# Two mixers in one kernel: block 1 projects groups 4 and 5 first, from the weights that block 0 left

## The chip, the cores and the metric

The kernel runs on one core of one Trainium2 chip. The metric is the device time in microseconds (us) from start to end of one execution. Three runs of the kernel before were timed, and one more execution was profiled. Engines are named as in the profile: PE is TensorE (PEld its weight loads), DVE is VectorE, ACT is ScalarE, POOL is GpSimd, SP is SyncE, which here only issues DMAs.

## The reference

Two layers of a sequence model, one after the other, on 2048 tokens of width 1024, all in float32. The change touches only the mixers of the first layer:

```python
mod = (c_act @ w_ada[l] + b_ada[l])[:, None, :]
sh1, sc1, ga1, sh2, sc2, ga2 = jnp.split(mod, 6, axis=-1)
h = rmsnorm(x, ln1_pre[l]) * (1.0 + sc1) + sh1
proj = h @ w_in[l]
q_a, k_a, v_a, q_h, f_h, i_h, g_h = jnp.split(proj, offsets, axis=-1)
attn = rmsnorm(swa_sink_alibi(q_a, k_a, v_a, attn_sinks[l]), attn_out_norm[l])
hg = hgrn2(q_h, f_h, i_h, lb_all[l])
hg = rmsnorm(hg, hgrn_out_norm[l].reshape(HGRN_HEADS, HGRN_VAL_DIM)).reshape(B, T, HGRN_WIDTH)
hg = hg * jax.nn.silu(g_h)
mix = jnp.concatenate([attn, hg], axis=-1) @ w_out[l]
x = x + ga1 * rmsnorm(mix, ln1_post[l])
```

One projection of width 2816 (`w_in`) feeds two mixers: a sliding-window attention (q_a, k_a, v_a) and a gated linear recurrence (q_h, f_h, i_h, g_h). Their outputs meet in `w_out`, a gated residual follows, and then a router with 32 experts. The six vectors sh1 to ga2 come from one product of a single row with `w_ada` (1024 x 6144, 24 MB). The second layer (chunked attention, a sparse attention with top-k, a merge) comes after and is not touched.

## The kernel before

The program is a row of stages; the first, `stage_front`, holds both mixers, the residual and the router. It takes the 2048 tokens in 16 blocks of 128 and is software-pipelined: in step s, from -1 up, block p = s + 1 is projected, block m = s is mixed, block t = s - 1 goes through `w_out`, the residual and the router. Each engine has its own list of work, written out by hand, and takes it strictly in order; semaphores tie the engines together.

**The projection.** `w_in` does not fit beside the rest, so each block loads it again, in six pieces (`PW`): group 0 is q_a, group 1 k_a and v_a (1 MB), and groups 2 to 5 are q_h, f_h, i_h, g_h. All but group 1 are 2 MB. There are two slots in `win`; group q goes to slot q % 2. SP loads in the order of the groups (`load_win`, L326), and waits ahead of a piece until PE has done the group that lay in the slot. Group 0 comes as 8 transfers of 256 KB, one a head (L336), since its columns are put in another order; the others come in one transfer each (L338). PE computes a group in `project` (L464): it waits for the piece and for `hT`, the block's normalized and transposed input, which DVE writes in `evacuate_h` (L972).

**The modulation.** `w_ada` comes in 24 pieces of 1 MB through four buffers (`load_ada`, L340). Pieces 0 to 7 are summed before the pipeline starts. Pieces 8 to 19 are summed on DVE, one column block each, by `ada(0)` to `ada(11)`: one instruction at L152 and seven at L154. A buffer is loaded again when its sum is done (`acc_ready`). PE's `modulation()` (L609), the first work of step 1, waits for `ada(11)`. The load of `w_out` (L376) does too. `ada_end`, on DVE, waits for `modulation()`.

**The ring.** Four PSUM banks are handed out in the order of `ring_order` (L194): a user of a bank waits for the reader of the fourth job before it.

**Step 0** projects block 1, mixes block 0, and sums pieces 12 to 19. It is the step that the change rewrites. On PE it runs: `xt(1)` (transposes of the input, L461), scores of the first head pair (`qk`, L495), the transposes of its probabilities (`tp`, L507), `qk` of the second pair, `project(1, 0)`, `tp`, `qk`, `turn_keys` (L533), `project(1, 1)`, `intra` (L540), `pv` (L518), `kv` (L551), `tp`, `qk`, `project(1, 2)`, `tp`, `project(1, 3)`, `pv`, `hgrn_out`, `turn_values`, `project(1, 4)`, `project(1, 5)`. Then step 1 starts with `modulation()`, `turn_mix` (L575), `xt(2)`, `qk`, `gate_rows` (L634), and `out_product` (L584), which is the first to need `w_out`.

On DVE it runs: `evacuate_h(1)`, `rowmax` of the first pair (L1030), `ada(4)`, `ada(5)`, `rowmax`, `ada(6)`, `ada(7)`, `rowmax`, `keys_turned`, `causal` (L1077), `update` (the recurrent state, L1086, behind `kv`), `rowmax`, `mean1`, `ada(8)`, `ada(9)`, `silu_q(1)`, `forget(1)` (L995), `ada(10)`, `ada(11)`, the end of the attention, `copy_i(1)`, `mixed(0)`, `cumulate(1)`, `silu_g(1)`. ACT computes the exponentials of the scores, the sigmoids of groups 2, 3 and 5 (`sig_q`, `sig_f`, `sig_g`) and the logarithm of `forget`'s result; each change between these functions is a load of a table (ACT_TABLE_LOAD).

Of the kernel before, what the change touches and what calls it, by code (L numbers as in the profile page):

```python
# [171 lines left out]
def stage_front(nc, g):  # L172
# [20 lines left out]
    def ring_order(s):  # L193
        p, m, t = parts(s)  # L194
        order = []
        if s == NB - 1:
            return [("mt0", t), ("mt1", t), ("w0", t), ("te", m), ("in", m), ("kv0", m), ("kv1", m), ("kv2", m), ("kv3", m), ("w1", t), ("oh", m)]
        if s == NB:
            return [("w0", t), ("ht0", t - 1), ("ht1", t - 1), ("w1", t), ("ht0", t), ("ht1", t), ("rt", t)]
        order += [("md", 0)] * (s == GATES_AT)  # L200
        order += [("md", 1)] * (s == LAST_GATE_AT)
        order += [("mt0", t), ("mt1", t)] * (t is not None)
        order += [("xt0", p), ("xt1", p)] * (p is not None)
        order += [("gr0", 0), ("gr1", 0)] * (s == GATES_AT)
        order += [("w0", t), ("w1", t)] * (t is not None)
        order += [("g0", p)] * (p is not None)
        order += [("gr0", 1), ("gr1", 1)] * (s == LAST_GATE_AT)
        order += [("te", m)] * (m is not None)
        order += [("g1", p)] * (p is not None)
        order += [("in", m)] * (m is not None)  # L210
        order += [("kv0", m), ("kv1", m), ("kv2", m), ("kv3", m)] * (m is not None)
        order += [("g2", p)] * (p is not None)
        order += [("g3", p)] * (p is not None)
        order += [("ht0", t), ("ht1", t)] * (t is not None)
        order += [("oh", m)] * (m is not None)
        order += [("g4", p)] * (p is not None)
        order += [("g5", p)] * (p is not None)
        order += [("rt", t)] * (t is not None)
        return order
# [6 lines left out]
    with ExitStack() as x:  # L226
# [96 lines left out]
        with nc.Block() as block:  # L323
            @block.sync
            def _(sp):
                def load_win(b, q):  # L326
                    c0, c1 = PW[q]
                    if q >= 2:
                        sp.wait_ge(done[f"g{q - 2}"], b + 1)
                    elif b:  # L330
                        sp.wait_ge(done[f"g{q + 4}"], b)
                    if q == 0:

                        for h in range(AH):
                            to = h % PAIRS * P + h // PAIRS * HD
                            sp.dma_start(win[:, 0, :, to:to + HD], wi[:, :, h * HD:(h + 1) * HD]).then_inc(win_loaded[0], 16)  # L336
                    else:
                        sp.dma_start(win[:, q % 2, :, 0:c1 - c0], wi[:, :, c0:c1]).then_inc(win_loaded[q % 2], 16)  # L338
# [14 lines left out]
                for s in STEPS:  # L353
# [10 lines left out]
                    for q in range(6):  # L364
                        if q == 3 and 1 <= s <= PIECES - LATER:
                            sp.wait_ge(late_ready, s)
                        load_win(p, q)
                        if q == 1 and 1 <= s <= PIECES - LATER:
                            n = LATER + s - 1
                            sp.dma_start(wl, wad[:, :, n * 256:(n + 1) * 256]).then_inc(late_loaded, 16)  # L370
                        for n in range(ahead, min(LATER, ahead + (2 if s == 0 else 1 if q >= 2 else 0))) if s <= 0 else ():
                            load_ada(n)
                            ahead = n + 1
# [66 lines left out]
            def _(pe):  # L440
# [22 lines left out]

                def project(b, q):  # L464
                    to = take(f"g{q}", b)
                    pe.wait_ge(win_loaded[q % 2], 16 * ((3 * b + q // 2 + 1) if q % 2 else ((AH + 2) * b + q // 2 + AH)))
# [189 lines left out]
                for s in STEPS[:-2]:  # L656
# [16 lines left out]
                    if t is not None:  # L673
                        out_product(t, 0)
                        out_product(t, 1)
                    if m is not None:
                        tp(m, 0)
                        qk(m, 1)
# [20 lines left out]
                    if p is not None:  # L699
                        project(p, 3)  # L700
# [7 lines left out]
                    if p is not None:  # L708
# [37 lines left out]
            def _(act):  # L746
# [41 lines left out]
                def sig_q(b):  # L788
                    act.wait_ge(done["g2"], b + 1)
                    if b:  # L790
                        act.wait_ge(read["g5"], b)
# [10 lines left out]
                def sig_g(b):  # L802
                    act.wait_ge(done["g5"], b + 1)
                    act.wait_ge(read["g2"], b + 1)
# [91 lines left out]
                for s in STEPS[:-2]:  # L896
# [6 lines left out]
                    if m is not None:  # L903
                        probsT(m, 0)
                        probs(m, 1)
                    if p is not None:
# [21 lines left out]
                    if p is not None:  # L928
                        sig_f(p)
                    if m is not None:  # L930
                        copy_values(m)
                        attention_end(m)
                        square_h(m)
                    if p is not None:
                        log_f(p)
                        sig_g(p)
# [23 lines left out]
            def _(v):  # L960
# [11 lines left out]
                def evacuate_h(b):  # L972
                    v.wait_ge(done["xt"], b + 1)
                    if b:
                        v.wait_ge(done["g5"], b)
                    for k in range(KD):
# [5 lines left out]
                def silu_q(b):  # L982
                    v.wait_ge(sigmoids, 2 * b + 1)
# [31 lines left out]
                def silu_g(b):  # L1015
                    v.wait_ge(sigmoids, 2 * b + 2)
# [227 lines left out]
                for s in STEPS[:-2]:  # L1244
# [25 lines left out]
                    if s == 0:  # L1270
                        ada(6)
# [26 lines left out]
                    if p is not None:  # L1298
# [13 lines left out]
                    if p is not None:  # L1312
                        copy_i(p)
                    if m is not None:
                        mixed(m)
                    if p is not None:
                        cumulate(p)
                        silu_g(p)
# [2074 lines left out]
```

## Time and profile before

| | |
|---|---|
| median of 3 runs | 4260.94 us (4257.38 to 4262.87) |
| the profiled execution | 4260.3 us, of which the span of the trace is 4258.5 us |
| mean granted clock of PE | 0.982 |
| busy share of the span | PE 96%, PEld 68%, DVE 58%, ACT 43%, POOL 25% |
| DMA over the whole span | 705.17 MB, mean 166 GB/s |
| the stretch in question | from 100 to 200 us, in the front stage |

The profile shows one execution. A timeline row gives the start of a group of like instructions, its length, its engine, its line, what it writes and reads, the count, and in brackets how long the engine sat idle before it and what ended that. A group's length includes short waits inside it. The granted clock (PEclk) is a share of TensorE's full 2.4 GHz: 1.00 is 2.4 GHz and 0.50 is 1.2 GHz. A row on a stretch counts the busy time of each engine in it, and gives the DMA share and the GB/s. SP rows (SPq) are the issues of DMAs: their length is how long SP was held by them, not how long the transfer took.

### The profile page before, as it was taken

What the parts mean: (1) busy time and instruction counts of PE and PEld (TensorE: products, weight loads), DVE (VectorE), ACT (ScalarE), POOL (GpSimd) and SP (SyncE); (2) the same over time, 40 slices, a digit from 0 to 9 for tenths busy, and PEclk for the clock granted to TensorE, in tenths of its full rate; (3) what the DMA queues carried; (4) which work ended last, traced back from release to release, by engine and by line L of the source; (5) the groups of instructions that cost most, each with busy time, mean ns of one, the idle gap of its engine ahead of it and who ended that gap; (6) DMA issues with size and microseconds to landing.
All of it is one profiled execution on the core that took longest, in us unless ns stands there. A gap on an engine that the chain in (4) does not pass through costs nothing. (4 is left out here: it accounts for less than half of the span.)

```text
span 4258.5 us, 68619 instructions
## 1 busy us (share of the span) xinstructions
PE 4079.5 (96%) x24687; PEld 2874.9 (68%) x24687; DVE 2481.7 (58%) x6089; ACT 1811.9 (43%) x3556; POOL 1074.9 (25%) x978
## 2 busy tenths in 40 slices
PE   7999999999999999999999999999879989999998
PEld 6777777777743333345456688988768878887775
DVE  3654545454453333336489877878957666556665
ACT  1243434343411111123268677775348767770000
POOL 0011111111125555532142344444642121000000
PEclk9899999999999999999999999999989999999999
DMA  9876656575536787648554644544563242114331
GB/s 277 272 220 185 212 150 219 171 210 175 169 135 260 267 293 254 258 139 258 153 149 116 165 143 134 148 128 131 158 179 103 57 109 69 57 63 141 131 103 65
DMA packets 662017, 705.17 MB, mean 166 GB/s; under 512 B 195904, under 2 KB 514848, under 8 KB 648752
## 3 DMA queue, kind: packets, MB, share of 16 engines
q1 hardware_dynamic: 570192, 495.68, 38.4%
q0 software_dynamic: 62016, 176.33, 12.0%
q10 hardware_dynamic: 29472, 28.78, 2.0%
q8 instruction: 198, 3.24, 0.3%
q14 instruction: 139, 1.14, 0.1%
HBM read 769.71 MB, written 135.36 MB: 213 GB/s over the span
## 5 line engine op out<-in xcount | busy, mean ns | idle before, releaser
L472 PE MATMUL f_ring<-f_hT,f_win 128*128 128x128 f32 x3072 | 362.0, 280 | 7.8 <-issue 4.3
L472 PEld LDWEIGHTS f_ring<-f_hT,f_win 128*128 128x128 f32 x3072 | 354.7, 196 | 12.8 <-issue 8.2
L1524 PE MATMUL e_ph<-e_gateup,e_rowsT 128*64 128x512 f32 x1536 | 341.9, 598 | 3.0 <-DVE e_rowsT L1692 2.3
L2385 ACT ACTIVATE l_rank<-l_score,l_trial 128x2048 bf16<-128x2048 f32 (+1 forms) x186 | 296.4, 1593 | 25.0 <-DVEq L2492 10.5
L2329 PE MATMUL l_dot<-arena 128*128 128x256 f32 x1272 | 290.1, 384 | 11.5 <-ACT l_dot L2403 10.0
L2329 PEld LDWEIGHTS l_dot<-arena 128*128 128x128 f32 x1272 | 243.9, 192 | 48.0 <-issue 12.4
L2970 DVE CUSTOM_DVE_ANT_0 sparse_scores<-sparse_s,arena 128x512 f32<-128x512 f32 (+3 forms) x320 | 185.4, 608 | 147.2 <-PE sparse_s L124 130.4
L392 POOL TENSOR_TENSOR f_small<-f_small,f_half 128x1 f32<-128x1 f32 (+1 forms) x80 | 51.6, 645 | 864.2 <-DVE f_small L970 269.4
L1524 PEld LDWEIGHTS e_ph<-e_gateup,e_rowsT 128*64 128x64 f32 x1536 | 107.9, 137 | 201.5 <-issue 195.2
L584 PE MATMUL f_ring<-arena,f_trio 128*128 128x512 f32 x512 | 225.6, 597 | 3.1 <-DVE f_trio L1041 3.0
L480 PE MATMUL f_ring<-f_win,f_hT 128*128 128x512 f32 x512 | 223.1, 593 | 3.8 <-issue 3.8
L1706 DVE TENSOR_TENSOR e_act<-e_ph,e_sig 128x256 f32<-128x256 f32 x48 | 20.4, 425 | 340.4 <-ACT e_sig L1572 340.4
L1858 PE MATMUL b_pp<-entry_w,b_xT 128*128 128x424 f32 (+1 forms) x512 | 206.0, 556 | 0.6 <-DVE b_xT L1963 0.6
L2458 DVE SCALAR_TENSOR_TENSOR l_score<-l_relu,l_w_sums,l_score 128x512 f32<-128x512 f32 (+3 forms) x266 | 191.5, 772 | 10.4 <-ACT l_relu L2357 1.6
L2928 ACT ACTIVATE sparse_probsT<-sparse_t 128x512 f32<-128x512 f32 (+3 forms) x320 | 153.2, 531 | 93.6 <-PE sparse_t L2858 91.1
L2277 PE MATMUL l_unit<-arena 128*128 128x512 f32 x352 | 177.8, 605 | 7.7 <-PEq L95 6.9
L2475 DVE TENSOR_SCALAR_CACHE_REDUCE l_tie<-l_score,l_trial 128x1792 bf16<-128x1792 f32 (+1 forms) x124 | 182.7, 1474 | 1.9
L2637 POOL TENSOR_TENSOR l_w_sums<-arena 128x512 f32<-128x512 f32 x59 | 79.8, 1352 | 399.5 <-DMA arena<-in_w_in 396.1
L480 PEld LDWEIGHTS f_ring<-f_win,f_hT 128*128 128x128 f32 x512 | 95.8, 190 | 119.6 <-issue 119.5
L1545 PE MATMUL e_py<-arena,e_actT 128*64 128x512 f32 x768 | 175.3, 598 | 0.7 <-DVE e_actT L1701 0.7
L584 PEld LDWEIGHTS f_ring<-arena,f_trio 128*128 128x128 f32 x512 | 95.7, 190 | 118.2 <-issue 113.0
L2357 ACT ACTIVATE l_relu<-l_dot 128x512 f32<-128x512 f32 (+3 forms) x304 | 152.3, 551 | 50.3 <-DVE l_score L2458 33.2
(510 smaller groups left out, 8992.0 us busy)
## 6 DMA issues: line engine op xcount, KB each, us to landing
f_win<-in_w_in SPq DMA_DIRECT2D x64, 2048.0 KB, 9.1
arena<-in_w_in SPq DMA_DIRECT2D x144, 512.0 KB, 3.9
f_win<-in_w_in SPq DMA_DIRECT2D x128, 256.0 KB, 5.0
mid_ys<-e_out SPq DMA_DIRECT2D x48, 512.0 KB
arena<-in_w_ada SPq DMA_DIRECT2D x20, 1024.0 KB, 11.2
f_win<-in_w_in SPq DMA_DIRECT2D x16, 1024.0 KB, 6.9
mid_gzT<-l_out SPq DMA_DIRECT2D x64, 256.0 KB, 4.0
arena<-mid_gzT SPq DMA_DIRECT2D x16, 1024.0 KB, 8.5
```

What stands on the lines that cost most here:

```text
L472: mm = nc.tensor.matmul(to[:, c * P:(c + 1) * P], w[:, k, c * P:(c + 1) * P], hT[:, k, :], start=(k == 0), stop=(k == KD - 1))
L480: mm = nc.tensor.matmul(to[:, :], hT[:, k, :], w[:, k, :], start=(k == 0), stop=(k == KD - 1))
L584: mm = nc.tensor.matmul(to[:, :], mixT[:, k, :], wout[:, k, n * 512:(n + 1) * 512], start=(k == 0), stop=(k == KD - 1))
L1524: mm = nc.tensor.matmul(ph[lane_cols(lane), t % 2, :], xT[:, k, lane_cols(lane)], wgu[:, stream(t, lane), :, k, :], start=(k == 0), stop=( ...
L1545: mm = nc.tensor.matmul(py[lane_cols(lane), n, :], aT[:, k, lane_cols(lane)], wd[:, stream(t, lane), k, n * 512:(n + 1) * 512], start=(k = ...
L1858: mm = nc.tensor.matmul(pp[i % 2][:, n, 0:c1 - c0], xT[:, i % 2, k, :], w[:, k, c0:c1], start=(k == 0), stop=(k == KD - 1))
L2277: mm = nc.tensor.matmul(pu[n % 2][:, :], w[:, n % WB, k, :], xT[:, 0, k, :], start=(k == 0), stop=(k == KD - 1))
L2329: mm = nc.tensor.matmul(to[:, 0:HALF], a[:, k, :], b[:, k, :], start=(fresh and k == 0), stop=(k == 3), skip_group_check=True)
L2385: last = nc.scalar.activation(unread_by_act[:, 0:WIDE[b]], score(b), ACT.Sign, bias=of_block(trial, b).bitcast(F32), scale=-1.0, accum_out ...
L2458: V.scalar_tensor_tensor(out=cols, in0=rel[:, d % RB, 0:n], scalar=gain, in1=cols, op0=ALU.mult, op1=ALU.add).then_inc(acc, 1)
L2475: V.tensor_scalar(to, score(b), at_least, None, op, ALU.add, accum_out=of_block(count, b))
L2970: V.tensor_tensor_reduce(S[:, h % 2, c * 512:c * 512 + w], bs[n % SB][:, 0:w], add, 1.0, GONE, ALU.add, ALU.max, mx[:, h % 2, c:c + 1]).th ...
```

## The change

In step 0 the groups of block 1 are projected in the order 4, 5, 0, 1, 2, 3. When block 0 is done, its pieces 4 and 5 still lie in the two slots, so block 1 uses them as they are and loads only pieces 0 to 3. All other blocks keep their order, and block 2 loads all six. With the groups move their readers: `copy_i(1)` and `silu_g(1)` on DVE come between the second `rowmax` and `ada(6)`, `sig_g(1)` on ACT behind the second pair's probabilities, and `sig_f(1)` and `forget(1)` go to the end of the step. SP issues the pieces of `w_ada` in pairs ahead of each piece of `w_in`, no longer behind it. The waits, the counts of loads and the order of the ring follow.

```diff
@@ ring_order
+        order += [("g4", p), ("g5", p)] * (s == 0)
         order += [("g0", p)] * (p is not None)
...
-        order += [("g3", p)] * (p is not None)
+        order += [("g3", p)] * (p is not None and s != 0)
         order += [("ht0", t), ("ht1", t)] * (t is not None)
         order += [("oh", m)] * (m is not None)
-        order += [("g4", p)] * (p is not None)
-        order += [("g5", p)] * (p is not None)
+        order += [("g3", p)] * (s == 0)
+        order += [("g4", p), ("g5", p)] * (p is not None and s != 0)
@@ load_win (SP)
                     if q >= 2:
                         sp.wait_ge(done[f"g{q - 2}"], b + 1)
+                    elif b == 1:
+                        sp.wait_ge(done[f"g{q + 4}"], 2)
+                    elif b == 2:
+                        sp.wait_ge(done[f"g{q + 2}"], 2)
                     elif b:
                         sp.wait_ge(done[f"g{q + 4}"], b)
@@ the loop of SP
-                    for q in range(6):
+                    for q in range(4 if p == 1 else 6):
+                        for n in range(ahead, ahead + 2) if s == 0 else ():
+                            load_ada(n)
+                            ahead = n + 1
...
                         load_win(p, q)
...
-                        for n in range(ahead, min(LATER, ahead + (2 if s == 0 else 1 if q >= 2 else 0))) if s <= 0 else ():
+                        for n in range(ahead, ahead + (q >= 2)) if s < 0 else ():
@@ PE
+                def loads(b, q):
+
+                    if b == 1 and q >= 4:
+                        b = 0
+                    return (3 * b if q % 2 else (AH + 2) * b + AH - 1) + q // 2 + 1 - (b > 1)
+
                 def project(b, q):
                     to = take(f"g{q}", b)
-                    pe.wait_ge(win_loaded[q % 2], 16 * ((3 * b + q // 2 + 1) if q % 2 else ((AH + 2) * b + q // 2 + AH)))
+                    pe.wait_ge(win_loaded[q % 2], 16 * loads(b, q))
...
                         out_product(t, 0)
                         out_product(t, 1)
+                    if s == 0:
+                        project(p, 4)
+                        project(p, 5)
                     if m is not None:
                         tp(m, 0)
                         qk(m, 1)
...
-                    if p is not None:
+                    if p is not None and s != 0:
                         project(p, 3)
...
                         turn_values(m)
-                    if p is not None:
+                    if s == 0:
+                        project(p, 3)
+                    elif p is not None:
                         project(p, 4)
                         project(p, 5)
@@ ACT
                         probs(m, 1)
+                    if s == 0:
+                        sig_g(p)
...
                         square_h(m)
+                    if s == 0:
+                        sig_f(p)
                     if p is not None:
                         log_f(p)
+                    if p is not None and s != 0:
                         sig_g(p)
@@ DVE
                     if b:
                         v.wait_ge(done["g5"], b)
+                    if b == 2:
+                        v.wait_ge(done["g3"], 2)
...
                     if s == 0:
+                        copy_i(p)
+                        silu_g(p)
                         ada(6)
                         ada(7)
...
-                    if p is not None:
+                    if p is not None and s != 0:
                         forget(p)
...
                         mixed(m)
+                    if s == 0:
+                        forget(p)
                     if p is not None:
                         cumulate(p)
```

On PE, from the transposes of block 1's input on, there stood before (f_xn is the normalized input, f_scores the scores, f_turned the turned probabilities, f_ring the banks of the projections; L472 is group 0):

```order
L461 MATMUL f_ring<-square,f_xn 128x128 x8
L495 MATMUL f_scores<-f_kT,f_qT 128x128 x2
L507 MATMUL f_turned<-square,f_probs 128x128 x2
L495 MATMUL f_scores<-f_kT,f_qT 128x128 x2
L472 MATMUL f_ring<-f_hT,f_win 128x128 x32
```

At the same place there stands now:

```order
L469 MATMUL f_ring<-square,f_xn 128x128 x8
L509 MATMUL f_scores<-f_kT,f_qT 128x128 x2
L494 MATMUL f_ring<-f_win,f_hT 128x512 x16
L521 MATMUL f_turned<-square,f_probs 128x128 x2
L509 MATMUL f_scores<-f_kT,f_qT 128x128 x2
L486 MATMUL f_ring<-f_hT,f_win 128x128 x32
```

Groups 4 and 5 (L494) have moved ahead of the first turned probabilities and of the second pair's scores; group 0 follows these as before.

On SP, from the load of block 2's input on, there stood before (f_win is the slots of `w_in`, arena the buffers of `w_ada`, `w_out` and the inputs):

```order
L361 DMA arena<-in_x 128x1024
L336 DMA f_win<-in_w_in 128x8x64 x8
L348 DMA arena<-in_w_ada 128x8x256 x2
L338 DMA f_win<-in_w_in 128x8x256
L348 DMA arena<-in_w_ada 128x8x256 x2
L338 DMA f_win<-in_w_in 128x8x512
L348 DMA arena<-in_w_ada 128x8x256 x2
L338 DMA f_win<-in_w_in 128x8x512
L348 DMA arena<-in_w_ada 128x8x256 x2
L338 DMA f_win<-in_w_in 128x8x512 x2
L376 DMA arena<-in_w_out 128x8x1024
```

At the same place there stands now:

```order
L366 DMA arena<-in_x 128x1024
L353 DMA arena<-in_w_ada 128x8x256 x2
L341 DMA f_win<-in_w_in 128x8x64 x8
L353 DMA arena<-in_w_ada 128x8x256 x2
L343 DMA f_win<-in_w_in 128x8x256
L353 DMA arena<-in_w_ada 128x8x256 x2
L343 DMA f_win<-in_w_in 128x8x512
L353 DMA arena<-in_w_ada 128x8x256 x2
L343 DMA f_win<-in_w_in 128x8x512
L384 DMA arena<-in_w_out 128x8x1024
```

Two transfers of 2 MB are gone, and each pair of `w_ada` pieces has moved ahead of one piece of `w_in`.

## Rows read from the trace of the kernel before

**Rows 1.** The page's first part: busy time and share of the span.
```profile
PE 4079.5 (96%) x24687; PEld 2874.9 (68%) x24687; DVE 2481.7 (58%) x6089; ACT 1811.9 (43%) x3556; POOL 1074.9 (25%) x978
```

**Rows 2.** PE's timeline in steps 0 and 1: start, length, line, idle before.
```profile
104.74 0.49 PE L495 MATMUL f_scores<-f_kT,f_qT 64*128 64x128 f32 x4
111.79 0.69 PE L507 MATMUL f_turned<-square,f_probs 128*128 128x128 f32 x2 [6.56 <-ACT f_probs L828]
...
113.13 9.95 PE L472 MATMUL f_ring<-f_hT,f_win 128*128 128x128 f32 x64
...
126.36 1.95 PE L477 MATMUL f_ring<-f_win,f_hT 128*128 128x128 f32 x16
...
133.73 2.09 PE L551 MATMUL f_ring<-f_hgrn,f_exps 32*128 32x128 f32 x32 [3.94 <-DVE f_aT L1077]
...
155.86 13.90 PE L480 MATMUL f_ring<-f_win,f_hT 128*128 128x512 f32 x32
169.59 1.84 PE L612 MATMUL f_ring<-f_one,f_trio 128*128 128x1 f32 x16
171.37 6.51 PE L618 MATMUL f_ring<-f_one,f_trio 128*32 128x1 f32 x128
...
184.82 13.90 PE L584 MATMUL f_ring<-arena,f_trio 128*128 128x512 f32 x32
...
199.73 7.41 PE L472 MATMUL f_ring<-f_hT,f_win 128*128 128x128 f32 x64
```

**Rows 3.** DVE's timeline over the same stretch, columns as in rows 2.
```profile
107.05 2.64 DVE L977 TENSOR_SCALAR f_hT<-f_ring,norm_scale,norm_shift 128x128 f32<-128x128 f32 x8
...
113.05 0.35 DVE L152 TENSOR_SCALAR f_trio<-arena,f_c_silu 128x256 f32<-128x256 f32 x1 [2.23 <-DMA arena<-in_w_ada]
113.48 3.86 DVE L154 SCALAR_TENSOR_TENSOR f_trio<-arena,f_c_silu,f_trio 128x256 f32<-128x256 f32 x7
...
135.88 4.76 DVE L1086 SCALAR_TENSOR_TENSOR f_state<-f_state,f_exps,f_ring 128x128 f32<-128x128 f32 x16 [2.38 <-PE f_ring L551]
...
143.98 0.15 DVE L970 TENSOR_SCALAR f_small<-f_small 128x1 f32<-128x1 f32 x1 [2.18 <-ACT f_junk L764]
...
153.42 1.11 DVE L995 TENSOR_SCALAR f_hgrn<-f_sig,f_lb 128x128 f32<-128x128 f32 x4 [0.34 <-ACT f_sig L796]
154.61 0.43 DVE L997 TENSOR_SCALAR f_hgrn<-f_hgrn 128x512 f32<-128x512 f32 x1
...
159.56 3.84 DVE L154 SCALAR_TENSOR_TENSOR f_trio<-arena,f_c_silu,f_trio 128x256 f32<-128x256 f32 x7
...
169.99 1.22 DVE L1005 TENSOR_TENSOR_SCAN f_sig<-f_within,f_hgrn 128x512 f32<-128x512 f32 x1
...
177.92 0.17 DVE L1177 COPY f_vec<-f_vec 128x16 f32<-128x16 f32 x1 [5.35 <-PE f_ring L618]
```

**Rows 4.** SP's timeline: issues of DMAs.
```profile
88.17 5.16 SPq L361 DMA_DIRECT2D arena<-in_x  x1
95.53 10.67 SPq L336 DMA_DIRECT2D f_win<-in_w_in  x8
...
163.42 0.37 SPq L376 DMA_DIRECT2D arena<-in_w_out  x1
```

**Rows 5.** Stretches: us, busy PE, PEld, DVE, ACT, POOL; PEclk, DMA share, GB/s.
```profile
36.00:48.00 12.00, 12.00 (x58) 12.00 (x59) 3.74 (x8) 0.00 (x0) 0.00 (x0) 1.00 1.10 223
...
128.00:152.00 24.00, 20.06 (x178) 18.73 (x178) 17.22 (x52) 6.81 (x17) 0.58 (x1) 0.86 1.07 368
160.00:163.00 3.00, 3.00 (x8) 1.33 (x7) 2.55 (x7) 0.00 (x0) 0.00 (x0) 1.00 0.00 1
...
112.00:116.00 4.00, 4.00 (x19) 3.44 (x19) 2.55 (x6) 0.38 (x1) 0.02 (x1) 0.50 1.09 350
```

**Rows 6.** Line 336 up to 260 us: time from issue to landing.
```profile
DMA to landing us min/median/max: 3.2/5.2/9.1
```

**Rows 7.** ACT's timeline in step 1: a table load and the sigmoid behind it.
```profile
225.40 1.28 ACT L792 ACT_TABLE_LOAD   x1
226.69 0.60 ACT L792 ACTIVATE f_sig<-f_ring 128x512 f32<-128x512 f32 x1
```

More of the change, by code:

```diff
@@ L790, in sig_q @@
                     if b:
-                        act.wait_ge(read["g5"], b)
+                        act.wait_ge(read["g5"], max(b, 2))
+                    if b == 2:
+                        act.wait_ge(read["g2"], 2)
                     nc.scalar.activation(sg[:, 0, :], ring("g2", b)[:, :], ACT.Sigmoid).then_inc(sigmoids, 1)
@@ L803, in sig_g @@
                     act.wait_ge(done["g5"], b + 1)
-                    act.wait_ge(read["g2"], b + 1)
+                    act.wait_ge(read["g5"] if b == 1 else read["g2"], 1 if b == 1 else b + 1)
                     nc.scalar.activation(sg[:, 0, :], ring("g5", b)[:, :], ACT.Sigmoid).then_inc(sigmoids, 1)
@@ L975, in evacuate_h @@
                         v.wait_ge(done["g5"], b)
+                    if b == 2:
+                        v.wait_ge(done["g3"], 2)
                     for k in range(KD):
@@ L982, in silu_q @@
                 def silu_q(b):
-                    v.wait_ge(sigmoids, 2 * b + 1)
+                    v.wait_ge(sigmoids, 4 if b == 1 else 2 * b + 1)
                     if b >= 2:
@@ L1015, in silu_g @@
                 def silu_g(b):
-                    v.wait_ge(sigmoids, 2 * b + 2)
+                    v.wait_ge(sigmoids, 3 if b == 1 else 2 * b + 2)
                     V.tensor_tensor(hx[:, b % 2, 4, :], ring("g5", b)[:, :], sg[:, 0, :], ALU.mult).then_inc(read["g5"], 1)
@@ L1297, in _ @@
                         silu_q(p)
-                    if p is not None:
+                    if p is not None and s != 0:
                         forget(p)
@@ L1311, in _ @@
                         means(m)
-                    if p is not None:
+                    if p is not None and s != 0:
                         copy_i(p)
@@ L1315, in _ @@
                         mixed(m)
+                    if s == 0:
+                        forget(p)
                     if p is not None:
                         cumulate(p)
+                    if p is not None and s != 0:
                         silu_g(p)
```

## The prediction

> **What bounds the kernel now.** I read the page first: PE is busy 96% of the span [rows 1], so a stretch of PE's work that starts later moves the end by as much, unless a wait behind it takes that up. Then I read the timelines of PE and DVE around step 0. PE idles twice, 6.56 us ahead of the first turned probabilities and 3.94 us ahead of the state products; from 133.73 to 184.82 no row shows idle time: groups 4 and 5 run from 155.86, the modulation from 169.59, the output product from 184.82 [rows 2]. DVE's last sum of step 0, `ada(11)`, ends at 159.56 + 3.84 = 163.40, and then DVE waits 5.35 us for the modulation, up to 177.92 [rows 3]. So at the start of step 1 PE is the late one, and DVE is 169.59 - 163.40 = 6.19 us ahead. Third, the DMA: from 128 to 152 it moves 368 GB/s at a share of 1.07, so it is full, but by 160 it stands still [rows 5], while PE still has ten microseconds of groups 4 and 5 to do. Nothing on PE after 133.73 waits for a transfer. The two pieces that go away, 4 MB, take 4.19 / 0.368 = 11.4 us of DMA time that no instruction waits for at the end of the step. What the change is worth is therefore decided by its new order, not by its bytes.
>
> **The change part by part.**
>
> *Groups 4 and 5 ahead, on PE.* They need block 1's `hT`, which DVE has written at 107.05 + 2.64 = 109.69 [rows 3]. PE is free at 105.23 [rows 2], so it idles 4.5 us in place of the old 6.56 and starts group 4 at 109.7. Two groups take 13.90 us at full clock [rows 2], 6.95 each. After this idle time the granted clock was 0.50, which is 1.2 GHz [rows 5], and group 0 took 9.95 us against 7.41 later [rows 2]: 2.54 more. The idle time up to 108 is the same in the new order, so I charge group 4 with the same 2.54. Group 4 ends at 119.2, group 5 at 126.1. Bounds: nothing, or 6.95 if all of group 4 runs at half the clock; I take the row's value.
>
> *Piece 0, on SP and the DMA.* Its slot is free only when group 4 of block 1 is done: 119.2, where it was issued at 95.53 before [rows 4]. Behind this wait on SP stand all further pieces of both weights. Ahead of it only `w_ada` pieces 12 and 13 can be issued, behind the input load of 88.17 to 93.33 [rows 4]; they are in well before 110, so `ada(4)` loses its 2.23 us wait [rows 3], but the queue then runs dry until 119: about as long as the 11.4 us that were saved. Piece 0 comes in 8 transfers: the first needs 3.2 us to land [rows 6]; the whole 2.1 MB went at 223 GB/s in a stretch that such transfers fill, 9.4 us, so the other seven take 8.2 [rows 5]. It lands at 119.2 + 3.2 + 8.2 = 130.6.
>
> *Group 0.* Before it PE does the first turned probabilities and the second scores (111.79 to 113.13 before [rows 2], 1.34 us), and is free at 127.4. It waits 3.2 us: a new wait of PE for a transfer. `rowmax` of the second pair, which follows these scores, comes at 127.4 too, so DVE idles till then from about 119, when two sums of 4.2 us [rows 3] that follow the first `rowmax` end. Group 0 takes 7.41, and after a wait like this one part of it at half clock: 0 to 2.5 more; I take 1.7, nearer to the row's 2.54. It ends at 139.7.
>
> *The chain to `kv`.* Before, group 0 ended at 113.13 + 9.95 = 123.08, group 1 at 126.36 + 1.95 = 128.31, 5.2 us later, and from there to `kv` at 133.73 it took 5.4, of which 3.94 was the wait for DVE's `causal` [rows 2]. Now DVE is free for `causal` in time, so 1.5 us remain, and about 0.2 for the hand-over. `kv` starts at 139.7 + 5.2 + 1.7 = 146.6 and ends, 2.1 later, at 148.7. Before, it ended at 133.73 + 2.09 = 135.82. It is 12.9 us late.
>
> *DVE from there to the end of `ada(11)`.* Before: 163.40 - 135.82 = 27.6 us, the 2.18 us wait for ACT in it included, and `forget(1)` (1.11 and 0.43, and 0.34 of wait) [rows 3]. `forget(1)` has moved behind, so 25.7 are left: 148.7 + 25.7 = 174.4, which is 11.0 later. `copy_i` and `silu_g` (two instructions of some 0.7) stand ahead of `ada(6)` and are covered there by the landing of piece 14, at 130.6 + 2.85 = 133.5.
>
> *Group 3 and the DMA.* After piece 0 the queue is full again: at 368 GB/s 1 MB takes 2.85 us. Behind piece 0 come two pieces of `w_ada`, piece 1 and two more of `w_ada`, 5 MB, then piece 2: it lands at 130.6 + 7 x 2.85 = 150.6. Two more of `w_ada` and piece 3 are another 4 MB: 162.0. PE does group 2 from 150.6 to about 159, then short steps, and group 3 until 170 to 174. That is beside DVE's 174.4, not behind it.
>
> *The start of step 1.* The modulation waits for `ada(11)`: 174.4 in place of 169.59, so 4.8 late; its lead of 6.19 us is used up. After `ada(11)` DVE has still to end the attention and to do the scan of `cumulate(1)`: 7.8 us before (163.40 to 171.21), and now `forget(1)`, 1.5, as well; so it comes to `ada_end` 1 to 3 us after PE's 8.3 us of modulation are done [rows 2, 3]. Most of this is covered by PE's turns of the mixed block and of block 2's input; I add 0.2. Sum: +5.0 us at the output product, and no gap behind it in PE's work that could take it up. `w_out`, 4 MB or 11.4 us at 368 GB/s, is issued when `ada(11)` is done: before at 163.42 [rows 4], 21.4 us ahead of its first use at 184.82; now 174.4 against 189.8, which leaves 15.4, still enough.
>
> The other edits (the ring's order, counts, `sig_q` and `evacuate_h(2)` with one more wait each) wait for things done earlier in the new order, hidden by PE's own work; two DMA instructions less on SP are worth nothing, since SP waits.
>
> A table load on ACT takes 1.28 us, and the sigmoid starts 0.01 behind it [rows 7]; the early `sig_g(1)` adds two such loads, one of them ahead of `silu_g(1)`, which then ends near 132.4, ahead of piece 14. The Trainium skill, ScalarE: Activation LUTs (What ACT_TABLE_LOAD costs), gives about 2.66 us for each switch, with a drain. By that `silu_g(1)` would end near 133.8 and the sum be +5.3; the row speaks for 1.29.
>
> **Forecast.** The profiled execution took 4260.3 us, 0.6 under the median; 4260.3 + 5.0 = 4265.3 us. With both half-clock charges at nothing (4.2 less on the chain to `kv`) it would be +0.8, with both at their upper ends (4.4 and 0.8 more) and 2 us of DVE's lateness uncovered +12.2.
>
> **Rivals.**
> - *Absorbed.* The clock stays up or DVE makes good what it lost in other waits (2.38 for `kv`, 2.18 for ACT [rows 3]); the modulation starts where it did. For it: DVE had 6.19 us of lead. Against: `kv` 12.9 late. 4260.3 plus or minus 1.5.
> - *The gap on PE is gained.* Groups 4 and 5 fill the 6.56 and the 3.94 us gaps, piece 0 comes in time, nothing new waits. Then PE gains 10.5: 4249.8. It needs piece 0 by 125.0, PE's free time at full clock (109.7 + 13.9 + 1.34), so issued 11.4 us earlier, by 113.6; against it, the slot is free at 116.6 at the earliest, 6.95 after 109.7.
> - *Half clock again at every wait.* Groups 4, 0, 2 and 3 each start after PE waited (for `hT`, piece 0, piece 2, and ACT or piece 3). At 2.54 each, as group 0 paid before [rows 2], that is 10.2 in place of the 4.2 in my sum, 6.0 more: +11, 4271.3. It decides if the granted clock falls at each of these waits; for it, the stretch from 128 to 152, which holds the old 3.94 us gap, has 0.86 in place of 1.00 [rows 5]. The Trainium skill, TensorE: Matmul & The Clock Gate (HAM oscillation), says that a PE that waits for its next slice of weights is throttled again and starts each slice cold. By that rule this rival would hold.
>
> **How the numbers follow.** The forecast, +1.5 to +8.5, gets 0.56; absorbed 0.19; the gap gained 0.05; half clock everywhere, or any sum above +8.5, 0.20. About 0.2%, 8.5 us, is what a measurement of this kernel can tell from no change: so faster 0.05, same 0.75 (forecast and absorbed), slower 0.20. The range is 4257 to 4273: below, the absorbed case less some 3 us, about what the fastest run lay under the median; above, the third rival and 1.7 more. The likeliest case's own range is 4261.8 to 4268.8.
>
> **What would show it.** In the new profile: group 4 starts at 109.7 and ends near 119; SP's piece 0 is issued there, not at 95; the DMA's GB/s fall to nearly nothing for some 12 us before it; PE waits for piece 0 near 127 to 131; `kv` ends near 148.7; `ada(11)` ends near 174 and the modulation starts right behind it; the output product starts near 190. It is wrong if `kv` ends before 143, if PE waits for group 3's piece behind `ada(11)`, or if the output product starts before 186 or after 193.

## The result, and the profile after

The changed kernel took 4271.52 us (median of 9 runs, 4267.09 to 4278.11), the kernel before, on the same chip, 4262.87 us (9 runs, 4257.38 to 4267.41). The ratio is 1.0025, with an interval of 1.0016 to 1.0034: slower by 8.65 us by the medians, by 0.0025 x 4262.87 = 10.7 by the ratio. The forecast was +5.0. The profiled execution after took 4272.48 us, its span 4270.7.

The page of the changed kernel, busy time by engine and the DMA's total, against [rows 1]:

```profile
PE 4079.9 (96%) x24687; PEld 2874.7 (67%) x24687; DVE 2492.7 (58%) x6089; ACT 1814.8 (42%) x3558; POOL 1073.7 (25%) x978
...
DMA packets 659937, 700.98 MB, mean 164 GB/s; under 512 B 195872, under 2 KB 514816, under 8 KB 646672
```

PE does the same work in a longer span. The 4 MB are gone (705.17 MB before). DVE is busy 11.0 us longer with the same 6089 instructions: some of them have become longer. 4.2 us of that are found below; most of the rest lies behind 1250 us, in stages that the change doesn't touch.

PE of the changed kernel in steps 0 and 1 (start, length, engine, line, output and inputs, count, idle before). All its times here are 0.77 us earlier than before for reasons that lie ahead of the change: the scores of the first head pair, called the first scores below, stand at 103.97, at 104.74 in [rows 2]. Differences below have this 0.77 added.

```profile
103.97 0.49 PE L509 MATMUL f_scores<-f_kT,f_qT 64*128 64x128 f32 x4
109.08 16.38 PE L494 MATMUL f_ring<-f_win,f_hT 128*128 128x512 f32 x32 [4.61 <-DVE f_hT L1005]
...
130.30 9.01 PE L486 MATMUL f_ring<-f_hT,f_win 128*128 128x128 f32 x64 [4.19 <-issue]
...
146.49 1.17 PE L565 MATMUL f_ring<-f_hgrn,f_exps 32*128 32x128 f32 x32 [0.44 <-DVE f_aT L1105]
...
152.21 10.29 PE L486 MATMUL f_ring<-f_hT,f_win 128*128 128x128 f32 x64 [3.76 <-DVE f_state L1114]
...
166.64 7.31 PE L486 MATMUL f_ring<-f_hT,f_win 128*128 128x128 f32 x64
173.79 1.84 PE L626 MATMUL f_ring<-f_one,f_trio 128*128 128x1 f32 x16
175.56 6.51 PE L632 MATMUL f_ring<-f_one,f_trio 128*32 128x1 f32 x128
...
190.93 3.75 PE L648 MATMUL f_ring<-f_trio,square 128*128 128x128 f32 x16 [4.34 <-DVE f_trio L1069]
194.47 14.59 PE L598 MATMUL f_ring<-arena,f_trio 128*128 128x512 f32 x32
```

Groups 4 and 5 are the row at 109.08, group 0 that at 130.30, `kv` 146.49, group 2 152.21, group 3 166.64, the modulation 173.79, the output product 194.47. The modulation stands where the forecast put it: 173.79 + 0.77 = 174.56 against 174.4. The output product does not: 194.47 + 0.77 = 195.24, 10.4 later than before where 5.0 was forecast. In between PE idles 4.34 us ahead of `gate_rows` (L648), waiting for DVE.

DVE and POOL of the changed kernel over that stretch (columns as before):

```profile
169.47 3.84 DVE L154 SCALAR_TENSOR_TENSOR f_trio<-arena,f_c_silu,f_trio 128x256 f32<-128x256 f32 x7
...
180.31 1.11 DVE L1023 TENSOR_SCALAR f_hgrn<-f_sig,f_lb 128x128 f32<-128x128 f32 x4
...
182.63 1.23 DVE L1033 TENSOR_TENSOR_SCAN f_sig<-f_within,f_hgrn 128x512 f32<-128x512 f32 x1 [0.70 <-ACT f_hgrn L821]
...
184.54 0.17 DVE L1205 COPY f_vec<-f_vec 128x16 f32<-128x16 f32 x1
...
185.46 4.73 DVE L1231 TENSOR_SCALAR f_trio<-square,f_gcol 128x128 f32<-128x128 f32 x8
190.10 1.27 DVE L1069 COPY f_trio<-f_ring 128x512 f32<-128x512 f32 x2
...
186.40 1.26 POOL L406 TENSOR_TENSOR f_exps<-f_hgrn,f_exps 128x512 f32<-128x512 f32 x1 [7.95 <-ACT f_exps L837]
187.62 2.48 POOL L410 TENSOR_TENSOR f_decayedT<-f_hgrn,f_exps 128x512 f32<-128x512 f32 x2
```

`ada_end` (184.54) comes 2.5 us after the modulation has ended on PE (175.56 + 6.51 = 182.07), since `forget(1)` and `cumulate(1)` (180.31 to 184.54) stand ahead of it. Then the eight instructions of `gate_diagonal` at L1231 take 4.73 us. Beside them POOL runs the three products of its `decays(1)`, L406 and L410, which `cumulate(1)` has released through ACT. In the kernel before, the same rows read:

```profile
178.84 1.66 DVE L1203 TENSOR_SCALAR f_trio<-square,f_gcol 128x128 f32<-128x128 f32 x8
180.41 1.28 DVE L1041 COPY f_trio<-f_ring 128x512 f32<-128x512 f32 x2
...
173.75 1.27 POOL L398 TENSOR_TENSOR f_exps<-f_hgrn,f_exps 128x512 f32<-128x512 f32 x1 [5.66 <-ACT f_exps L816]
174.98 2.51 POOL L402 TENSOR_TENSOR f_decayedT<-f_hgrn,f_exps 128x512 f32<-128x512 f32 x2
```

There POOL worked while DVE waited for the modulation [rows 3: 5.35 of idle time], and was done 1.3 us before the diagonals began; these took 1.66. The two copies behind them (L1041), which `gate_rows` waits for in the changed kernel (L1069 there), began at 180.41, and PE came to `gate_rows` only at 182.57, 2.16 later, without idle time.

The lateness carries through the front stage. The line of the output product, before and then after, up to 1600 us (count, min/median/max ns, first and last start):

```profile
L584 PE MATMUL f_ring<-arena,f_trio x512: 592/592/1063, 184.8 to 1213.6; 128*128 128x512 f32 x171
```

```profile
L598 PE MATMUL f_ring<-arena,f_trio x512: 592/592/1061, 194.5 to 1221.6; 128*128 128x512 f32 x171
```

At the first start the change is 9.7 behind by these columns, at the last 8.0; with the 0.77, 10.4 and 8.8. The 1.6 or so that come back are PE's clock in this one execution of the kernel before: from 532 to 540 us its granted clock was 0.68, in the same work after it was 1.00. The kernel before without the two loads (below) takes 1027.1 us from the first start to the last (184.5 to 1211.6), as the changed kernel does, and the kernel before 1028.8. So 8.8 us leave the front stage against this execution, and some 10 against one without the slow stretch; the times, +8.65 by the medians and +10.7 by the ratio, fit both and can't tell them apart. The two profiled spans differ by 12.2; the rest arises in later stages that the change doesn't touch, between two single executions, and its cause is not shown.

### The profile page after: what moved, and what is told of

Read it like the earlier page. It is cut to its first block and busy times, and to the rows that moved or that the text cites. A ratio compares the mean times of both kernels' runs of the same rounds, so it can differ in the third digit from the quotient of the medians.

```text
span 4270.7 us, 68619 instructions
## 1 busy us (share of the span) xinstructions
PE 4079.9 (96%) x24687; PEld 2874.7 (67%) x24687; DVE 2492.7 (58%) x6089; ACT 1814.8 (42%) x3558; POOL 1073.7 (25%) x978
## 5 line engine op out<-in xcount | busy, mean ns | idle before, releaser
L486 PEld LDWEIGHTS f_ring<-f_hT,f_win 128*128 128x128 f32 x3072 | 354.7, 196 | 20.9 <-issue 12.6
L494 PE MATMUL f_ring<-f_win,f_hT 128*128 128x512 f32 x512 | 225.5, 598 | 8.5 <-DVE f_hT L1005 4.6
L494 PEld LDWEIGHTS f_ring<-f_win,f_hT 128*128 128x128 f32 x512 | 96.8, 192 | 126.0 <-issue 126.0
```

The source lines that it names most:

```text
L486: mm = nc.tensor.matmul(to[:, c * P:(c + 1) * P], w[:, k, c * P:(c + 1) * P], hT[:, k, :], start=(k == 0), stop=(k == KD - 1))
L494: mm = nc.tensor.matmul(to[:, :], hT[:, k, :], w[:, k, :], start=(k == 0), stop=(k == KD - 1))
```

## The experiments

Theory A: the 5.4 us beyond the forecast come from the start of step 1, where `ada_end` now stands behind `forget(1)` and `cumulate(1)`, and where POOL's decays now run beside the diagonals and slow them. Theory B: the diagonals are slow for another reason, the transfers that run at that time. For the forecast's own step, that the loss before step 1 is the wait for piece 0, there is a test of its own.

**forget(1) and cumulate(1) behind the gate.** They go from the end of DVE's step 0 to step 1, behind `gate_copy(0)`.

```diff
                         gate_copy(0)
+                        forget(m)
+                        cumulate(m)
...
-                    if s == 0:
-                        forget(p)
-                    if p is not None:
+                    if p is not None and s != 0:
                         cumulate(p)
```

> The changed kernel, with forget(1) and cumulate(1) taken out of the end of DVE's step 0 and put into step 1, behind the gate rows' copy. Theory A (DVE's order at the start of step 1 made the miss: it came to ada_end 2.5 us after PE's modulation, and its eight diagonals then ran beside POOL's decays and took 4.73 us in place of 1.66): the diagonals take 1.7 us again, ada_end starts at PE's end of the modulation near 182.1, the output product starts between 187.5 and 189.5 where it started at 194.47, and the whole is 5 to 7 us under the changed kernel, still 3 to 6 us over the kernel before. Rival B (the load of w_out and of the next input, which fill the DMA until about 189, slow the diagonals): they still take over 4 us, the output product starts at 191 to 193. Rival C (half clock at each of PE's waits): no change in what PE pays in step 0, the output product at 192 or later.

Measured: 4265.60 us (10 runs) against 4260.14 (19 runs), ratio 1.0012 (1.0002 to 1.0022): 5.1 us slower than before by the ratio, the forecast's sum, but with an interval of 0.9 to 9.4. The interval touches that of the changed kernel (1.0016 to 1.0034), so the times alone hardly part the two; the traces do. DVE and POOL in this run, and one stretch (us, busy PE, PEld, DVE, ACT, POOL; PEclk, DMA share, GB/s):

```profile
182.73 0.18 DVE L1205 COPY f_vec<-f_vec 128x16 f32<-128x16 f32 x1 [1.40 <-PE f_ring L632]
...
183.66 1.66 DVE L1231 TENSOR_SCALAR f_trio<-square,f_gcol 128x128 f32<-128x128 f32 x8
...
196.54 1.27 POOL L406 TENSOR_TENSOR f_exps<-f_hgrn,f_exps 128x512 f32<-128x512 f32 x1 [17.16 <-ACT f_exps L837]
...
184.00:188.00 4.00, 4.00 (x26) 3.55 (x25) 4.00 (x14) 0.00 (x0) 0.00 (x0) 0.64 1.03 392
```

`ada_end` waits for PE again, and the diagonals take 1.66 with POOL at rest, although the DMA moves 392 GB/s from 184 to 188, the stretch that begins while they run. POOL's products have gone to 196.54, beside the output product, which takes its usual 13.90. The output product starts at 189.06, 84.24 after the first scores (80.08 before, 90.50 in the changed kernel).

**POOL's decays of block 1 wait for the diagonals.** One wait on POOL; DVE's order stays as changed.

```diff
                     pool.wait_ge(k_ready, m + 1)
+                    if m == 1:
+                        pool.wait_ge(diags, 1)
```

> The changed kernel, in which POOL's decays of block 1 wait for the first gate's diagonals to be done; DVE's order and all DMAs as in the changed kernel. Theory A: DVE still comes to ada_end near 184.5, but the eight diagonals take 1.7 us, not 4.7, and the output product starts 3.0 to 3.7 us earlier, near 191; the copies behind them, which read PSUM, keep their 1.27 and 2.63 us with POOL now beside them. Rival B (DMA): the diagonals still take 4 to 5 us and the output product starts at 194 or later.

Measured, in one run: 4266.88 us. `ada_end` is as late as in the changed kernel, but:

```profile
184.82 0.17 DVE L1207 COPY f_vec<-f_vec 128x16 f32<-128x16 f32 x1
...
185.74 1.66 DVE L1233 TENSOR_SCALAR f_trio<-square,f_gcol 128x128 f32<-128x128 f32 x8
187.31 1.28 DVE L1071 COPY f_trio<-f_ring 128x512 f32<-128x512 f32 x2
188.51 2.63 DVE L1007 TENSOR_SCALAR f_hT<-f_ring,norm_scale,norm_shift 128x128 f32<-128x128 f32 x8
...
187.56 1.27 POOL L408 TENSOR_TENSOR f_exps<-f_hgrn,f_exps 128x512 f32<-128x512 f32 x1 [8.83 <-DVE f_trio L1233]
...
188.14 2.02 PE L650 MATMUL f_ring<-f_trio,square 128*128 128x128 f32 x16 [1.28 <-DVE f_trio L1071]
```

The transfers are issued as in the changed kernel; only POOL has moved, and the diagonals are back at 1.66. Theory B falls. Now the copies from PSUM (L1071) and `evacuate_h` (L1007) run beside POOL, and they take what they take elsewhere (1.27 at L1069 above, 2.64 in [rows 3]). PE idles 1.28 ahead of `gate_rows` in place of 4.34, and `gate_rows` takes 2.02 in place of 3.75. The output product starts 85.47 after the first scores: 1.2 more than in the run before, which is what DVE's late `ada_end` costs by itself, and 5.0 less than in the changed kernel, which is what the collision costs. That is more than the 3.0 to 3.7 expected: with the shorter wait PE is also spared most of its half clock in `gate_rows`.

**No load of piece 0 for block 1** (the counts of loads that PE waits for follow).

```diff
                 def load_win(b, q):
                     c0, c1 = PW[q]
+                    if (b, q) == (1, 0):
+                        return
```

> The changed kernel without the load of piece 0 for block 1: block 1's group 0 is computed from the piece 4 that lies in the slot, so its output is not the reference's. It takes away PE's wait for piece 0 (4.19 us) and 9.4 us from the queue, and SP no longer stops for group 4. Theory A (the late piece 0 sets the chain over group 0, group 1 and kv to ada(11)): group 0 starts near 126, right behind the second scores, kv ends near 142 to 143 in place of 147.7, ada(11) ends near 168.5 in place of 173.3, and the output product starts 4 to 5.5 us earlier, near 189.5. Rival (DVE's own sums are the chain, whatever piece 0 does): ada(11) ends within 1.5 us of 173.3.

Measured, in one run: 4265.99 us. PE, DVE and POOL:

```profile
126.11 7.41 PE L488 MATMUL f_ring<-f_hT,f_win 128*128 128x128 f32 x64
...
168.35 3.45 PE L628 MATMUL f_ring<-f_one,f_trio 128*128 128x1 f32 x16 [4.83 <-DVE f_trio L154]
...
180.45 4.73 DVE L1233 TENSOR_SCALAR f_trio<-square,f_gcol 128x128 f32<-128x128 f32 x8
...
181.39 1.27 POOL L408 TENSOR_TENSOR f_exps<-f_hgrn,f_exps 128x512 f32<-128x512 f32 x1 [7.95 <-ACT f_exps L839]
```

Counted from the first scores (104.21 here), group 0 starts 4.4 earlier without the wait for piece 0, and takes 7.41 in place of 9.01; the modulation starts 64.14 after them, 5.7 earlier than in the changed kernel and 0.7 earlier than before. So without piece 0 nothing is left of the loss ahead of step 1 (the run also spares the queue 2 MB and SP its stop, and can't part these from PE's wait). The modulation waits 4.83 for `ada(11)`, so DVE is what is late there, as the forecast said. But the diagonals and POOL meet here too, at another time, and the diagonals take 4.73 again: that loss is independent of the wait.

**The kernel before without the two loads.** Block 1 loads four pieces, groups 4 and 5 are computed from what lies in the slots, in the old order (the counts of loads that PE waits for follow).

```diff
-                    for q in range(6):
+                    for q in range(4 if p == 1 else 6):
```

> The kernel before, in its old order, without the loads of pieces 4 and 5 for block 1: its groups 4 and 5 are computed from the pieces 2 and 3 that lie in the slots, so its output is not the reference's. It is the saved 4 MB alone. My theory (no instruction waits for these bytes in the old order): groups 4 and 5 of block 1 start within 0.5 us of 155.9, the output product within 0.5 us of 184.8, no difference in time (ratio 0.999 to 1.001). Rival (the 11.4 us of DMA time are worth something in themselves): the output product starts 2 to 10 us earlier.

Measured: 4262.09 us (10 runs), ratio 1.0005 (0.9995 to 1.0015): no difference. The output product starts at 184.45, 80.44 after the first scores, against 80.08. No worth of the 4 MB by themselves can be seen.

**A mended order.** `forget(1)` and `cumulate(1)` late as in the first run; five pieces of `w_ada` ahead of piece 0 in place of two; on PE the first turned probabilities and the second pair's scores between groups 4 and 5; on DVE `ada(6)` and `ada(7)` ahead of `copy_i` and `silu_g`, `ada(8)` and `ada(9)` right behind them, and `ada(10)` ahead of `mean1` and `silu_q`, so that DVE works while PE does groups 4 and 5. The core of the edit, without what it shares with the first run:

```diff
@@ the loop of SP
-                        for n in range(ahead, ahead + 2) if s == 0 else ():
+                        for n in range(ahead, ahead + (5, 0, 1, 2)[q]) if s == 0 else ():
@@ PE
                         project(p, 4)
-                        project(p, 5)
...
                         qk(m, 1)
+                    if s == 0:
+                        project(p, 5)
@@ DVE
+                        ada(6)
+                        ada(7)
                         copy_i(p)
                         silu_g(p)
-                        ada(6)
-                        ada(7)
+                        ada(8)
+                        ada(9)
```

> The changed kernel with four more moves in step 0: five pieces of w_ada are issued ahead of piece 0 and no more ahead of piece 1; PE does the first turned probabilities and the second scores between groups 4 and 5; DVE does ada(6) and ada(7) ahead of copy_i and silu_g, ada(8) and ada(9) right behind them and ada(10) before silu_q; forget(1) and cumulate(1) stand in step 1 behind the gate rows' copy. If the late DVE chain (kv to ada(11), four sums behind kv) is what remained, ada(11) now ends by 165 and PE's group 3 sets the modulation: it starts at 166 to 168, the output product at 181 to 184, that is 0 to 3 us ahead of the kernel before and 10 to 13 ahead of the changed one; ratio to the kernel before 0.9990 to 1.0003. Rival (piece 0 and the queue behind it remain the bound whatever DVE does): the wait for piece 0 is still there, group 3 starts at 164 or later, the output product at 187 or later and the ratio 1.0005 or more.

Measured: 4259.43 us (11 runs) against 4259.95 (21 runs), ratio 0.9995 (0.9986 to 1.0004). It is 12 us faster than the changed kernel timed in the same series (below), and not measurably faster than the kernel before. PE, SP and DVE:

```profile
131.91 9.01 PE L486 MATMUL f_ring<-f_hT,f_win 128*128 128x128 f32 x64 [4.14 <-issue]
...
169.49 1.84 PE L626 MATMUL f_ring<-f_one,f_trio 128*128 128x1 f32 x16
...
183.64 13.90 PE L598 MATMUL f_ring<-arena,f_trio 128*128 128x512 f32 x32
...
120.09 7.78 SPq L341 DMA_DIRECT2D f_win<-in_w_in  x8
...
177.82 0.18 DVE L1206 COPY f_vec<-f_vec 128x16 f32<-128x16 f32 x1 [6.62 <-PE f_ring L632]
```

`ada(11)` is done 5.4 us before the modulation starts (SP issues `w_out`, which waits for it, at 164.15), so DVE has its lead back. The modulation starts at 169.49, not at the 166 to 168 expected: PE itself is late, since it still waits 4.14 for piece 0, and it comes to the modulation from group 3 without a break. The output product starts 78.61 after the first scores, 1.5 less than before, and that is too little to be seen in the time.

**The changed kernel once more**, unaltered, in the same series.

> The changed kernel once more, unaltered, to have its time and its trace a second time beside the others. Theory A: the diagonals take 4.7 us beside POOL's decays again, the output product starts 4.5 to 6 us after that of the kernel with forget(1) moved, ratio to the kernel before 1.0016 to 1.0034. If the 4.73 us were an accident of one execution, the diagonals take 1.7 to 3 us here.

Measured: 4271.58 us (11 runs), ratio 1.0022 (1.0013 to 1.0031). The collision is there again, with the same length:

```profile
187.45 4.73 DVE L1231 TENSOR_SCALAR f_trio<-square,f_gcol 128x128 f32<-128x128 f32 x8
...
188.40 1.26 POOL L406 TENSOR_TENSOR f_exps<-f_hgrn,f_exps 128x512 f32<-128x512 f32 x1 [7.94 <-ACT f_exps L837]
```

Taken together, from the first scores to the output product, beside the times:

| kernel | us on PE | time, us | ratio to before |
|---|---|---|---|
| before | 80.08 | 4262.87 (9), 4260.14 (19), 4259.95 (21) | 1 |
| before without the loads | 80.44 | 4262.09 (10) | 1.0005 |
| changed, forget late | 84.24 | 4265.60 (10) | 1.0012 |
| changed, no piece 0 | 85.04 | 4265.99 (1) | |
| changed, POOL waits | 85.47 | 4266.88 (1) | |
| changed | 90.50, again 90.99 | 4271.52 (9), 4271.58 (11) | 1.0025, 1.0022 |
| mended order | 78.61 | 4259.43 (11) | 0.9995 |

The forecast's point in the column on PE is 80.08 + 5.0 = 85.1. Each ratio is taken to the kernel before as timed beside that run. The two executions of the changed kernel differ by 0.5 in that column.

## Why the prediction was wrong in one step

The direction was right and the time lay inside the range, but the size was missed: +5.0 was forecast, +8.7 to +10.7 measured. That is above the forecast's case of +1.5 to +8.5; to more than that, together with the half-clock rival, the prediction had given 0.20. The interval excludes no change, where "same" had 0.75. And the output product came after 193, which the prediction had named as a sign of being wrong. Its steps one by one, its figures against the changed kernel's plus 0.77:

- *Groups 4 and 5, the clock there.* Start 109.7 forecast, 109.85 found. They took 16.38, so 2.48 over the 13.90 at full clock; 2.54 was charged.
- *Piece 0 and the dry queue.* Issued at 119.2 forecast, 119.40 found. Stretches of the changed kernel show the queue dry ahead of it and filling behind it (columns as in [rows 5]); the third holds most of `gate_rows` and is taken up below:

```profile
108.00:112.00 4.00, 2.92 (x4) 1.40 (x5) 3.81 (x10) 0.88 (x4) 3.27 (x3) 0.50 0.00 0
...
120.00:124.00 4.00, 4.00 (x10) 1.71 (x9) 0.00 (x0) 0.00 (x0) 0.00 (x0) 1.00 1.25 232
...
192.00:196.00 4.00, 4.00 (x15) 3.15 (x15) 3.21 (x10) 0.00 (x0) 0.00 (x0) 0.52 1.27 237
```

```profile
118.63 7.70 SPq L341 DMA_DIRECT2D f_win<-in_w_in  x8
```

- *Group 0.* It waits 4.19 (3.2 forecast) and runs 1.60 over the 7.41 (1.7 charged); it ends at 140.08, 0.4 later than forecast.
- *kv* ends at 147.66 + 0.77 = 148.43 (148.7 forecast). Here two misses cancel, which is luck: it starts 0.7 later than forecast and runs 1.17 us, where the prediction took the 2.09 of [rows 2]. *ada(11)* ends at 173.31 + 0.77 = 174.08 (174.4).
- *silu_g(1) and the table.* DVE ends it at 131.53 (132.4 forecast), and then waits for piece 14:

```profile
130.07 0.69 DVE L1045 TENSOR_TENSOR f_hgrn<-f_ring,f_sig 128x512 f32<-128x512 f32 x1 [2.26 <-ACT f_sig L826]
133.25 0.35 DVE L152 TENSOR_SCALAR f_trio<-arena,f_c_silu 128x256 f32<-128x256 f32 x1 [2.49 <-DMA arena<-in_w_ada]
```

  So the charge of nothing was right, and the +0.3 by the Trainium skill, ScalarE: Activation LUTs (What ACT_TABLE_LOAD costs), is not borne out here: the piece came 2.5 us after the end of `silu_g`, and the load took 1.28, with the sigmoid 0.01 behind it:

```profile
128.15 1.28 ACT L826 ACT_TABLE_LOAD   x1
129.44 0.60 ACT L826 ACTIVATE f_sig<-f_ring 128x512 f32<-128x512 f32 x1
```

- *Group 3* ends at 173.95, beside DVE's 173.31, as forecast, although group 2 started 2.4 later than forecast: piece 2, issued at 139.34, took 12.8 us and landed at 152.14. The modulation was to wait for `ada(11)`. In the second run of the changed kernel it does, for 1.01 us; in this one no idle time stands ahead of it, as group 2 ran 10.29 in place of 8.89, and PE itself was the last by half a microsecond. That the start agrees within 0.2 is in part luck.
- *The step that failed is "Most of this is covered by PE's turns of the mixed block and of block 2's input; I add 0.2".* It stood for 5.46: from the end of the modulation to the start of `gate_rows` it took 4.69 before (177.88 to 182.57) and 8.86 after (182.07 to 190.93), 4.17 more, and from there to the output product 3.54 in place of 2.25, 1.29 more. The lateness of `ada_end` was named, with 1 to 3 us (2.5 found), and the run with POOL's wait shows that by itself it costs 1.2, not 0.2. The rows fit that: `gate_rows` starts 0.83 after the copies where it waits for them (190.10 to 190.93) and started 2.16 after them before, so about 1.3 of the 2.5 is covered. What the step left out is whom the moved work releases: `cumulate(1)` lets ACT and then POOL start, and POOL's three products now fall on the diagonals, 3.07 us, with PE's idle time and its drop to half the clock behind it (granted 0.52 from 192 to 196; `gate_rows` takes 3.75, 2.41 before, 2.02 in the run with POOL's wait). By the table the collision is worth 5.0; no bound of the sum had it. With `forget(1)` and `cumulate(1)` behind the gate, so without late `ada_end` and without collision, the change costs 4.2 on PE by the table, where the sum without its 0.2 has 4.8, and +5.1 in time, within 0.9 to 9.4: the rest of the sum is borne out to about a microsecond.

Of the rivals, *absorbed* is out, as `kv` ends 12.6 late and the modulation starts 5.0 late, and *the gap gained* is out, as piece 0 is issued at 118.63 and had to be by 113.6. *Half clock again at every wait* gave 4271.3, almost what was measured, but for a reason that the rows refute. The Trainium skill, TensorE: Matmul & The Clock Gate (HAM oscillation), says that a PE which waits for its next slice starts it cold, and the rows agree: 2.48, 1.60 and 2.88 over the full-clock length behind waits of 4.61, 4.19 and 3.76. But the first two were in the sum, the third, group 2, lies beside DVE's sums, and group 3 did not wait and took 7.31. At the start of the modulation, 174.56 against 174.4, nothing of the 6.0 that this rival adds is to be seen; the run with late `forget(1)`, whose waits in step 0 are the same, is 5 slower than before and not 11. Half clock does add to the miss, but at `gate_rows`, a wait that this rival did not name and that the collision makes. That a time agrees with a rival's is no evidence until its place in the trace is found.

## What to carry to other kernels

When an edit moves an instruction to a later place on its engine, follow what it releases as well as what it delays: the engines behind it start later too, and the question is what they then run beside. The lead of an engine that is not the bound can be spent only once: here the 6 us absorbed the late loads and were then missing at the next hand-over. Bytes that were saved where no instruction waits for a transfer were worth nothing here (+0.05%, within its interval), and a slot that is kept for reuse is a slot that cannot be loaded ahead.

## What the runs showed of the hardware

In these runs VectorE's `tensor_scalar` from SBUF to SBUF waits when a `tensor_tensor` of GpSimd is already under way, instruction by instruction. The diagonals of the changed kernel, first those up to 186.39 us and then those from there on (durations min/median/max in ns, first and last start), with GpSimd's second line:

```profile
L1231 DVE TENSOR_SCALAR f_trio<-square,f_gcol x5: 281/281/286, 185.5 to 186.2; 128x128 f32<-128x128 f32 x5
...
L1231 DVE TENSOR_SCALAR f_trio<-square,f_gcol x3: 1297/1299/1300, 186.4 to 188.9; 128x128 f32<-128x128 f32 x3
...
L410 POOL TENSOR_TENSOR f_decayedT<-f_hgrn,f_exps x2: 1261/1262/1262, 187.6 to 188.8; 128x512 f32<-128x512 f32 x2
```

Five start before GpSimd's first product at 186.40 and take 0.28 us each; the other three start at 186.4, 187.7 and 188.9, as GpSimd's products start at 186.4, 187.6 and 188.8, and take 1.30 each: 3 x (1.30 - 0.28) = 3.06, the whole of 4.73 - 1.66. GpSimd loses nothing: its products take 1.26 and 2.48, and took 1.27 and 2.51 before. So each of the three lasts as long as the instruction of GpSimd that it starts with, which reads as a wait for the whole of it. The Trainium skill, SBUF — State Buffer (Who interferes with whom), says that the two engines share a pair of ports, that `tensor_scalar` can take it, and that whoever comes second waits for the whole instruction. The trace agrees with the wait; of the ports it shows nothing. VectorE's instructions that read PSUM took their usual 1.28 and 2.63 beside the same products when GpSimd's were put there. A second place in the changed kernel shows the wait too: the first instruction of `ada(4)`, at 109.98, took 1.44 beside the decays of block 0, and 0.35 elsewhere. The kernel before has it as well, and it could have been read there ahead of the forecast: at 110.32, beside GpSimd's products of block 0 (from 109.53), a `tensor_scalar` of two columns took 0.50, and 0.17 at 122.15.

```profile
109.98 1.44 DVE L152 TENSOR_SCALAR f_trio<-arena,f_c_silu 128x256 f32<-128x256 f32 x1
```

```profile
110.32 0.50 DVE L1034 TENSOR_SCALAR f_small<-f_small 128x2 f32<-128x2 f32 x1
```

In a profile such an instruction has no idle time ahead of it, since the wait is counted in its length: the sign here is a maximum of more than four times the median (1300 against 284 ns) in a group of equal instructions.
